# A hybrid decoder layer on eight cores: SiLU from its own activation table outside attention, PSUM banks lent between tiles, a plan with slack, and a staged front

## The chip, the cores and the metric

The kernel runs on one Trainium2 chip, on 8 cores, each of which computes one sequence of the batch with the same program; the cores exchange nothing. A core has five engines that run their own instruction streams in order and wait for each other by semaphores: TensorE (PE, matmuls into eight PSUM banks 0 to 7), VectorE (DVE), ScalarE (ACT, activation functions from tables), GpSimd (POOL, which here also issues the weight transfers) and SyncE (SP, which issues transfers of x and of the output). The metric is the device time of the slowest core in microseconds (us).

## What is computed

Per sequence x has 2048 tokens of 1024 channels. Three sub-layers follow each other, each with a residual: a half-step feed-forward block, a token mixing, and a second half-step feed-forward block.

```python
def swiglu(h, w1, w3, w2):
    return (jax.nn.silu(h @ w1) * (h @ w3)) @ w2          # 1024 -> 2816 -> 1024

x = x + 0.5 * swiglu(rms_norm(x, ffn1_norm), ffn1_w1, ffn1_w3, ffn1_w2)
z = rms_norm(x, mix_norm) @ w_in
q, k, v, qi, ki, wi, u, g_attn, g_pool = split(z)          # q, k with norm and rope; qi, ki with rope
score[t, s] = sum_h wi[t, h] * relu(qi[t, h] . ki[s])      # causal; 256 best keys per query are kept
y_attn = softmax attention of q over the kept keys         # 8 heads, one shared k and v
y_pool = linear(trailing mean of u over 2, 4, 8, 16 tokens - u)
merged = sigmoid(g_attn) * (y_attn @ proj_attn) + sigmoid(g_pool) * (y_pool @ proj_pool)
x = x + merged @ w_out
x = x + 0.5 * swiglu(rms_norm(x, ffn2_norm), ffn2_w1, ffn2_w3, ffn2_w2)
```

## The kernel before

**Tiling.** The tokens form 4 chunks of 512 and 16 query tiles of 128. A feed-forward block is one chunk through one of the two feed-forward layers; eight blocks run in the order of `BLOCKS`, the first layer's chunks 0, 1, 2 first, then both layers mixed. A block has 22 *units*: for each, eight matmuls u1 (weights w1) and eight u3 (w3) of 512 columns in banks 0 to 2, which rotate. ScalarE evicts u1 as tanh(h/2) (`th`, L749); VectorE makes th = (th + 1) * u1 (L952), which frees the bank of u1, and then gT = th * u3 (L959), which frees the bank of u3. So SiLU is made from tanh, and a factor 2 is taken back by 0.25 at the block's end. After the 22 units come 8 x 22 down matmuls (`d`, L539) and the residual (L967).

**Token mixing.** For each chunk: squares on ScalarE (`ms`, `fs` for the feed-forward norm), their sum on GpSimd, sums over channels and 1/rms by two small matmul steps, and the normed activations on VectorE (`mt`, `ft`: L979, L948, in two halves of four operations). Then keys and values (`kv`, `kd1`, `kd2`, `kt`), index queries (`i0` to `i2`), queries (`q0` to `q3`), pooling (`p0` to `p2`). For each query tile: scores (`sc`: two matmuls into two banks, two relus on ScalarE into one of two R buffers, L828, and two accumulating steps on VectorE, L1091 and L1094); a bracket (`br`) and a search of 16 bisections for the threshold of the 256 best keys (`cn`: 11 on ScalarE, L837 to L841, 5 on VectorE, L1124 to L1130); the mask (`mk`), its transposes (`mx`); then per 128 keys q.k in two banks (`qk`), exp on ScalarE (L855, L856), the mask's product on VectorE (L1151), and p.v into banks 6 and 7 (`pv`, L670); at the tile's end (`fin`) the row sums are copied by ScalarE, a reciprocal (L1157) and two products (L1162) follow on VectorE. At a chunk's end the gates, projections and w_out (`ga`, `pa`, `gp`, `pp`, `wo`).

**Banks.** Banks 0 to 2 belong to the feed-forward groups, 3 to 5 are a ring (`RING`) for all steps of the mixing, 6 and 7 hold the attention output.

**Order.** `make_plan` writes one list, `PLAN`. It keeps eleven threads of steps (`makers`, by rank), each with what a step needs, what each engine spends on it (`parts`, by hand-set prices) and how many ring banks it takes; it repeatedly takes the step that TensorE would wait for least. All five engines walk this one list and issue their part of each step, so each engine's order is fixed, and a late result holds up what stands behind it on its engine. Sine and cosine tables for rope (`tab`, L890 to L932) are one step of the plan, 23 instructions in a row on VectorE. The weights of a unit come by one transfer each (`lw`, L1210, L1213), four slots ahead; x by four transfers a chunk (`xl`, L1334).

Of the kernel before, what the change touches and what calls it, by code (L numbers as in the profile page):

```python
# [16 lines left out]
NT = 16  # L17
NF = 22
EPS = 1e-6
NIT = 16  # L20
# [44 lines left out]
def make_plan():  # L65
# [4 lines left out]
    bank_free = {b: 0.0 for b in RING}  # L70
    order = []
    MM = 0.22

# [11 lines left out]
    def ffn():  # L85
        for i in range(FW_SLOTS):
            yield load_fw(i)
        for fb in range(8):
            for f in range(NF):
                n = 22 * fb + f  # L90
                for half in range(2):
                    need = [("lw", 33 * fb + f)]
                    if f == 0:
                        need += [("ft", fb, half)]
                    if half == 0 and n:
                        need += [("u3", n - 1, 0)]
                    parts = [("pe", 4 * MM)] + ([("act", 0.6), ("dve", 0.72)] if half else [])
                    yield need, ("u1", n, half), parts, None
                for half in range(2):
                    parts = [("pe", 4 * MM)] + ([("dve", 0.72)] if half else [])  # L100
                    yield [], ("u3", n, half), parts, None
# [3 lines left out]
            for dj in range(8):  # L105
                for g, (f0, f1) in enumerate(DOWN):
# [4 lines left out]
                    if g == 0 and dj >= 2:  # L111
                        need += [("d", fb, dj - 2, 5)]
# [8 lines left out]
    def ffn_norm():  # L121
        for fb, (k, c) in enumerate(BLOCKS):
            for j in range(8):
                need = [("wo", c, j)] if k else [("xl", c)]
                yield need, ("fs", fb, j), [("act", 0.62)] + ([("pool", 1.3)] if j else []), None
            yield [("fs", fb, 7)], ("fr", fb), [("pe", 1.0), ("dve", 0.3), ("pool", 1.1)], ((1, RING), 1)
            yield [("fr", fb)], ("fb", fb), [("pe", 1.5), ("act", 0.62)], ((1, RING), 1)
            for half in range(2):
                need = [("fb", fb)] + ([("u3", 22 * fb - 1, 1)] if fb else [])
                yield need, ("ft", fb, half), [("dve", 2.9)], None  # L130

    def mix_in():
        yield [("u3", 4, 1)], ("tab",), [("dve", 16.0), ("act", 3.0)], None
        yield [], ("xl", 1), [], None
        for j in range(MW_SLOTS):
            yield load_mix(j)
        for c in range(4):
# [5 lines left out]
            for half in range(2):  # L143
                need = [("mb", c)] + ([("wo", c - 2, 7)] if c >= 2 else [])
                yield need, ("mt", c, half), [("dve", 2.9)], None
# [4 lines left out]
            for tl in range(4):  # L150
                t = 4 * c + tl
                yield [("mt", c, 1), ("lm", LOAD_AT[0, c])], ("kv", t), [("pe", 0.9), ("act", 0.4)], ((1, RING), 1)
            yield from next_mix(0, c)
            yield [("kv", 4 * c + 3)], ("kd1", c), [("dve", 1.0), ("pool", 1.0)], None
            yield [("kd1", c)], ("kd2", c), [("dve", 5.0)], None
            yield [("kd2", c)], ("kt", c), [("pe", 0.6), ("act", 1.2)], ((1, RING), 1)
            for tl in range(4):
# [3 lines left out]
                yield [("i0", t)], ("i1", t), [("dve", 2.7)], None  # L161
                yield [("i1", t)] + ([("tile", t - Q_RING)] if t >= Q_RING else []), ("i2", t), [("pe", 0.35), ("act", 0.6)], ((1, RING), 1)
# [31 lines left out]
    def scores():  # L194
        no = 0
        for t in range(NT):
            c = t // 4
            for (j, s0, n) in score_units(t):
# [4 lines left out]
                yield need, ("sc", no), [("pe", 0.08 + MM * us), ("act", 0.36 + 0.9 * us), ("dve", 0.34 + 1.1 * us)], ((2, RING), 1)  # L203
# [3 lines left out]
    def search():  # L207
        for t in range(NT):
            span = (t + 1) * 128
            yield [("tile", t)], ("br", t), [("dve", span * 0.0021 + 1.4 if t >= 2 else 0.2)], None  # L210
# [1236 lines left out]
```

## Time and profile before

| | |
|---|---|
| median of 3 runs | 1959.51 us (1888.57 to 2009.38) |
| profiled execution, its own time | 1891.32 us |
| its span (slowest core) | 1889.8 us |
| spans of the eight cores | 1878.7 to 1889.8 us |
| mean granted TensorE clock of that core | 0.925 of full speed |
| PE busy | 1575.2 us (83%) |
| DVE busy | 1137.3 us (60%) |
| ACT busy | 932.7 us (49%) |
| POOL busy | 543.4 us (29%) |
| chain that ended last, by engine | PE 48%, DVE 20%, ACT 12%, issue 10%, DMA 5%, POOL 4% |

The profiler records one execution. A busy share is an average over stages with different limits, so the stages are looked at apart. "Idle before" an instruction is the time in which its engine had nothing to do ahead of it, with the releaser, the instruction of another engine that ended this wait. Idle time counts on the engine that others wait for; on an engine with time to spare it costs nothing. The granted clock of TensorE has two levels, 1.2 and 2.4 GHz; 1.00 in a row of stages is 2.4 GHz throughout.

### The profile page before, as it was taken

The numbers are of one execution on the slowest core, as the hardware profiler recorded it, in microseconds if no ns is written. First come the engines' busy times: TensorE is split into PE (matmuls) and PEld (weight loads), VectorE is DVE, ScalarE is ACT, GpSimd is POOL, SyncE is SP. The second block draws the span as 40 slices with busy tenths as digits, with TensorE's granted clock in tenths as the row PEclk, the third lists the DMA queues.
The fourth block names the chain that finished last, engine by engine and source line by source line (L and its number), as shares of the span: only waits on it lengthen the run. The fifth ranks groups of instructions, "written<-read, shape, count | busy, mean of one in ns | idle before, by whom it ended". The sixth has DMA issues, their size and how long they took to land.

```text
span 1889.8 us, 25974 instructions; the slowest of 8 cores (1878.7 to 1889.8 us)
## 1 busy us (share of the span) xinstructions
PE 1575.2 (83%) x7128; PEld 657.9 (35%) x7128; DVE 1137.3 (60%) x1786; ACT 932.7 (49%) x1736; POOL 543.4 (29%) x698
## 2 busy tenths in 40 slices
PE   3699788898899786876998899878977988678798
PEld 1244333343333333322343334323323333213343
DVE  1432578557766666686768666886656777432331
ACT  1211344554566655546677674456476777632110
POOL 3313424333322334423223332322223210003211
PEclk9899999989999898888999999898998999859899
DMA  6899657793769646446876577355783565708397
GB/s 150 132 140 174 133 89 110 137 187 68 123 120 155 103 83 132 76 82 119 165 126 111 99 140 140 60 91 105 143 162 60 95 110 97 162 9 136 61 152 155
DMA packets 63354, 221.69 MB, mean 117 GB/s; under 512 B 7152, under 2 KB 7408, under 8 KB 63216
## 3 DMA queue, kind: packets, MB, share of 16 engines
q0 software_dynamic: 53712, 186.34, 60.1%
q1 hardware_dynamic: 9504, 33.70, 5.3%
q8 instruction: 63, 1.03, 0.2%
q14 instruction: 75, 0.61, 0.1%
HBM read 389.55 MB, written 16.78 MB: 215 GB/s over the span
## 4 chain that ended last, share of the span: by engine, by line
PE 48%; DVE 20%; ACT 12%; issue 10%; DMA 5%; POOL 4%; DVEq 1%; ACTq 0%; SPq 0%; POOLq 0%
PE pp L539 10%; PE pp L523 10%; PE pp L511 10%; ACT maskb L837 4%; PE pp L680 4%; DVE sc L1094 3%; PE pp L592 2%; DVE rcp L1157 2%; PE pp L697 2%; DMA fw<-ffn_down 2%; DMA xs<-x 2%; PE pp L660 2%; DVE maskb L1124 2%; ACT R L828 2%; PE pp L670 2%
## 5 line engine op out<-in xcount | busy, mean ns | idle before, releaser
L523 PE MATMUL pp<-hT,fw 128*128 128x512 bf16 x1408 | 363.1, 397 | 75.8 <-DVE th L952 75.5
L511 PE MATMUL pp<-hT,fw 128*128 128x512 bf16 x1408 | 364.3, 398 | 30.8 <-DVE gT L959 15.6
L539 PE MATMUL pp<-gT,fw 128*128 128x512 bf16 x1408 | 336.4, 391 | 17.8 <-DVE gT L959 10.1
L828 ACT ACTIVATE R<-pp,wabs 128x512 f32<-128x512 f32 (+3 forms) x320 | 186.9, 620 | 180.4 <-DVE sc L1094 81.6
L1094 DVE SCALAR_TENSOR_TENSOR sc<-R,wsgn,sc 128x512 f32<-128x512 f32 (+3 forms) x280 | 217.3, 776 | 73.2 <-ACT R L828 54.7
L837 ACT ACTIVATE maskb<-sc,sm 128x384 bf16<-128x384 f32 (+13 forms) x154 | 201.0, 1305 | 45.9 <-DVE sm L1130 44.0
L1210 POOL DMA_DIRECT2D fw<-ffn_up x176 | 98.0, 557 | 434.2 <-PE pp L523 392.3
L523 PEld LDWEIGHTS pp<-hT,fw 128*128 128x128 bf16 x1408 | 135.0, 101 | 252.0 <-issue 120.7
L749 ACT ACTIVATE th<-pp 128x512 f32<-128x512 f32 x176 | 104.4, 594 | 239.2 <-PE pp L511 238.7
L952 DVE SCALAR_TENSOR_TENSOR th<-th,pp 128x512 f32<-128x512 f32 x176 | 120.4, 684 | 148.5 <-ACT th L749 147.9
L511 PEld LDWEIGHTS pp<-hT,fw 128*128 128x128 bf16 x1408 | 136.3, 101 | 208.8 <-issue 73.1
L539 PEld LDWEIGHTS pp<-gT,fw 128*128 128x128 bf16 x1408 | 135.7, 100 | 193.4 <-issue 51.6
L1151 DVE TENSOR_TENSOR E<-E,mT 128x1024 bf16<-128x1024 bf16 x136 | 99.9, 739 | 132.5 <-ACT E L856 132.1
L959 DVE TENSOR_TENSOR gT<-th,pp 128x512 bf16<-128x512 f32 x176 | 120.5, 684 | 46.3 <-PE pp L523 42.6
L1233 POOL DMA_DIRECT2D mw<-mix_w x108 | 59.4, 553 | 249.4 <-PE pp L697 148.5
L680 PE MATMUL pp<-hTc,mw 128*128 128x512 bf16 x512 | 125.7, 390 | 4.0 <-DMA mw<-mix_w 3.2
L855 ACT ACTIVATE E<-pp 128x512 bf16<-128x512 f32 x136 | 80.3, 590 | 68.1 <-PE pp L661 67.8
L1213 POOL DMA_DIRECT2D fw<-ffn_down x88 | 48.5, 552 | 225.1 <-PE pp L539 127.1
L1124 DVE TENSOR_SCALAR_CACHE_REDUCE maskb<-sc,sm 128x384 bf16<-128x384 f32 (+13 forms) x70 | 103.1, 1473 | 13.4 <-ACT sm L841 13.4
L670 PE MATMUL pp<-E,vaug 128*128 128x512 bf16 x272 | 91.0, 421 | 5.8 <-DVE E L1151 4.0
L967 DVE SCALAR_TENSOR_TENSOR xs<-pp,xs 128x512 f32<-128x512 f32 x64 | 43.9, 687 | 80.7 <-PE pp L539 80.5
L1239 POOL TENSOR_TENSOR nacc<-nacc,nsq 128x512 f32<-128x512 f32 x56 | 73.3, 1308 | 64.4 <-ACT nsq L738 60.8
(166 smaller groups left out, 2002.0 us busy)
## 6 DMA issues: line engine op xcount, KB each, us to landing
fw<-ffn_up POOLq DMA_DIRECT2D x176, 512.0 KB, 6.6
fw<-ffn_down POOLq DMA_DIRECT2D x88, 512.0 KB, 7.0
mw<-mix_w POOLq DMA_DIRECT2D x64, 384.0 KB, 6.3
mw<-mix_w POOLq DMA_DIRECT2D x40, 512.0 KB, 7.2
xs<-x SPq DMA_DIRECT2D x32, 512.0 KB, 9.4
x<-xs SPq DMA_DIRECT2D x16, 512.0 KB, 8.8
out<-xs SPq DMA_DIRECT2D x16, 512.0 KB, 5.5
mw<-mix_w POOLq DMA_DIRECT2D x4, 400.0 KB, 6.3
```

Of the source, the lines that this page charges most:

```text
L511: mm = e.matmul(bank(b), lhsT=wv[:, c, :], rhs=hT[:, c, :], start=c == 0, stop=c == 7)
L523: mm = e.matmul(bank(b), lhsT=wv[:, c, :], rhs=hT[:, c, :], start=c == 0, stop=c == 7)
L539: mm = e.matmul(bank(b), lhsT=fslot[i % FW_SLOTS][:, q % 16 * 128:q % 16 * 128 + 128], rhs=gT[:, f, :], start=f == 0, stop=f == 21)
L670: mm = e.matmul(bank(6 + hp), lhsT=vaug[:, jj, hp * 64:hp * 64 + 128], rhs=E[no % 2][:, hp * 512:hp * 512 + 512], start=jj == 0, stop=jj == t)
L680: mm = e.matmul(bank(b), lhsT=wv[:, c, :], rhs=hTc[m // 8 % 2][:, c, :], start=c == 0, stop=c == 7)
L749: e.activation(out=th[n % 2], in_=bank(b), func=AF.Tanh, scale=0.5).then_inc(a_th, 1)
L828: e.activation(out=Rr[hp][:, 0:n], in_=bank(b, n), func=AF.Relu, scale=wabs[:, t, 2 * j + hp:2 * j + hp + 1]).then_inc(a_s, 1)
L837: e.activation(out=maskb[:, 0:span], in_=sc[t % 2][:, 0:span], func=AF.Sign, scale=-1.0, bias=mid, accum_out=cnta).then_inc(a_cnt, 1)
L952: e.scalar_tensor_tensor(out=th[n % 2], in0=th[n % 2], scalar=1.0, in1=bank((52 * (n // 22) + 2 * (n % 22)) % 3), op0=ALU.add, op1=ALU.mul ...
L959: e.tensor_tensor(out=gT[:, n % 22, :], in0=th[n % 2], in1=bank((52 * (n // 22) + 2 * (n % 22) + 1) % 3), op=ALU.mult).then_inc(v_g, 1)
L1094: e.scalar_tensor_tensor(out=scv, in0=Rr[hp][:, 0:n], scalar=wsgn[:, t, h:h + 1], in1=scv, op0=ALU.mult, op1=ALU.add).then_inc(v_s, 1)
L1124: e.tensor_scalar(out=maskb[:, 0:span], in0=sc[t % 2][:, 0:span], scalar1=mid, scalar2=None, op0=ALU.is_ge, op1=ALU.add, accum_out=cnt).th ...
```

## The change

- **SiLU.** Where the plan says so (`SILU[n]`), a unit's ScalarE step uses the function Silu in place of Tanh, the VectorE step th falls away, and gT becomes 2 * th * u3. In the compiled program a table load stands at each turn between Silu and Exp and nowhere else but at the start. The plan keeps which table stands, charges 1.3 us for a change, and returns to Silu once 6 us have gone by since the last step of q.k; in between it uses Tanh as before. The result is 22, 18, 19, 12, 11, 15, 4 and 22 units with Silu in the eight blocks, 123 of 176. There are 36 such turns.
- **Banks.** From a tile's `fin` to the next tile's first `qk` the ring may also take banks 6 and 7.
- **Plan.** Steps whose last part is not on TensorE end 0.3 us later in the plan (`SLACK`; not for the search). The units wait in the plan for their banks as they do in the program. Long VectorE steps are cut so that others can come between: `ft` and `mt` into eight, `kd2` into three, `i1`, `br` and `fin` into two. Prices are changed a little.
- **R.** Three buffers in place of two.
- **Front.** The sums of squares of the first block are on VectorE, no longer on GpSimd. The tables' 21 steps are spread over units. The load of the second chunk of x waits for unit 14, and the second weight transfer for the second quarter of x. The four first loads of mixing weights come later.
- **vaug** (values with ones between for the row sums): ones are set once, and each value is stored once, not twice.

```diff
+    SLACK = 0.3
 ...
-                    if half == 0 and n:
-                        need += [("u3", n - 1, 0)]
-                    parts = [("pe", 4 * MM)] + ([("act", 0.6), ("dve", 0.72)] if half else [])
+                    if half == 0 and n >= 2:
+                        need += [("u3", n - 2, 1)]
+                    parts = [("pe", 4 * MM)] + ([("silu", 0.6)] if half else [])
 ...
-            for half in range(2):
-                need = [("fb", fb)] + ([("u3", 22 * fb - 1, 1)] if fb else [])
-                yield need, ("ft", fb, half), [("dve", 2.9)], None
+            for j in range(8):
+                need = [("fb", fb)] + ([("u3", 22 * fb - 1, 1)] if fb else [])
+                yield need, ("ft", fb, j), [("dve", 0.73)], None
 ...
-        yield [("u3", 4, 1)], ("tab",), [("dve", 16.0), ("act", 3.0)], None
-        yield [], ("xl", 1), [], None
+        for i in range(21):
+            yield [("u3", 3 + i // 2, 1)], ("tab", i), [("dve", 0.8)], None
+        yield [], ("tab", 21), [("act", 3.8)], None
+        yield [("u3", 15, 1)], ("xl", 1), [], None
 ...
-            need = [("pv", e - 1)] + ([("pa", 2 * t - 1)] if t and t % 4 == 0 else [])
-            yield need, ("fin", t), [("act", 1.2), ("dve", 4.9)], None
+            yield [("pv", e - 1)], ("fin", t, 0), [("act", 1.2), ("dve", 3.4)], None
+            yield ([("pa", 2 * t - 1)] if t and t % 4 == 0 else []), ("fin", t), [("dve", 1.5)], None
 ...
-                b = tuple(sorted(sorted(banks[0][1], key=lambda z: max(bank_free[z], held.get(z, 0.0)))[:banks[0][0]]))
+                ring = banks[0][1] + (() if attending else (6, 7))
+                b = tuple(sorted(sorted(ring, key=lambda z: max(bank_free[z], held.get(z, 0.0)))[:banks[0][0]]))
 ...
+        if parts and parts[-1][0] == "silu":
+            if table == "exp" and now - since > 6.0:
+                table = "silu"
+                free["act"] += 1.3
+            silu[what[1]] = table == "silu"
+            parts = parts[:-1] + [("act", 0.6)] + ([] if table == "silu" else [("dve", 0.72)])
 ...
+        if parts and parts[-1][0] != "pe" and what[0] not in ("cn", "br"):
+            when += SLACK
+            for z in b:
+                bank_free[z] += SLACK
 ...
-                        busy[b] = (v_u, n + 1)
+                        busy[b] = (a_th, n + 1) if SILU[n] else (v_u, n + 1 - sum(SILU[m] for m in range(n)))
 ...
+                    if SILU[n]:
+                        e.activation(out=th[n % 2], in_=bank(b), func=AF.Silu).then_inc(a_th, 1)
+                    else:
+                        e.activation(out=th[n % 2], in_=bank(b), func=AF.Tanh, scale=0.5).then_inc(a_th, 1)
 ...
-                        if no >= 1:
-                            e.wait_ge(v_s, 2 * no - 1 + hp)
-                        e.activation(out=Rr[hp][:, 0:n], in_=bank(b, n), func=AF.Relu, scale=wabs[:, t, 2 * j + hp:2 * j + hp + 1]).then_inc(a_s, 1)
+                        r = 2 * no + hp
+                        if r >= 3:
+                            e.wait_ge(v_s, r - 2)
+                        e.activation(out=Rr[r % 3][:, 0:n], in_=bank(b, n), func=AF.Relu, scale=wabs[:, t, 2 * j + hp:2 * j + hp + 1]).then_inc(a_s, 1)
 ...
+                elif kind == "fs" and step[1] == 0 and step[2]:
+                    j = step[2]
+                    e.wait_ge(a_fsq, j + 1)
+                    if j >= 2:
+                        e.wait_ge(v_fa, j - 1)
+                    e.tensor_tensor(out=nacc, in0=nacc, in1=nsq[j % 2], op=ALU.add).then_inc(v_fa, 1)
 ...
+                    if SILU[n]:
+                        e.wait_ge(a_th, n + 1)
+                        e.scalar_tensor_tensor(out=gT[:, n % 22, :], in0=th[n % 2], scalar=2.0, in1=u3, op0=ALU.mult, op1=ALU.mult).then_inc(v_g, 1)
 ...
+                    if i == 1:
+                        e.wait_ge(d_x[1], 16)
 ...
-                    if ch >= 2:
+                    if ch == 1:
+                        e.wait_ge(v_g, 14)
+                    else:
```

**Three places in the order.** First VectorE in the first block, around the sine tables (sc and sinT are tables in work, gT the product of a unit). Before, from the fifth unit's gT on:

```order
L959 TENSOR_TENSOR gT<-th,pp 128x512
L890 CAST sc<-sc 128x16
L896 TENSOR_TENSOR sc<-sc,cst_sb 128x512
L900 TENSOR_SCALAR sinT<-sc 128x512
L903 TENSOR_SCALAR sc<-sinT 128x512
L906 CAST sc<-sc 128x512
L909 CAST sc<-sc 128x512
L912 SCALAR_TENSOR_TENSOR sinT<-sc,sinT 128x512
```

The block goes on for sixteen more rows to the small product `bsc`, and only then th and gT of the next unit follow. Now, from the first step on sinT (L1004 is gT):

```order
L947 TENSOR_SCALAR sinT<-sc 128x512
L1004 SCALAR_TENSOR_TENSOR gT<-th,pp 128x512
L949 TENSOR_SCALAR sc<-sinT 128x512
L951 CAST sc<-sc 128x512
L1004 SCALAR_TENSOR_TENSOR gT<-th,pp 128x512
L953 CAST sc<-sc 128x512
L955 SCALAR_TENSOR_TENSOR sinT<-sc,sinT 128x512
L1004 SCALAR_TENSOR_TENSOR gT<-th,pp 128x512
L957 TENSOR_SCALAR sc<-sinT 128x512
L959 TENSOR_TENSOR sinT<-sinT,sc 128x512
```

No th stands between any more, and after every gT come two steps of the tables.

Second ScalarE around the first keys of attention (mT is the transposed mask, E the exponentials, R the relu evictions, th the eviction of u1). Before:

```order
L849 ACTIVATE mT<-pp 128x128
L855 ACTIVATE E<-pp 128x512
L856 ACTIVATE E<-pp 128x512
L790 ACTIVATE qiT<-pp 128x512
L749 ACTIVATE th<-pp 128x512
L828 ACTIVATE R<-pp,wabs 128x256 x4
L784 ACTIVATE scr<-pp 128x512
L828 ACTIVATE R<-pp,wabs 128x256 x2
```

Now (L787 is the Silu of a unit, L789 its Tanh, L896 and L897 the exponentials):

```order
L890 ACTIVATE mT<-pp 128x128
L787 ACTIVATE th<-pp 128x512
L896 ACTIVATE E<-pp 128x512
L897 ACTIVATE E<-pp 128x512
L789 ACTIVATE th<-pp 128x512
L830 ACTIVATE qiT<-pp 128x512
L903 ACTIVATE rcp<-pp 64x512
L904 ACTIVATE rcp<-pp 64x512
L869 ACTIVATE R<-pp,wabs 128x384 x2
L787 ACTIVATE th<-pp 128x512
```

A Silu now stands right ahead of the exponentials and another one six rows behind them, so the table changes ahead of L896 and again ahead of the second L787.

Third TensorE between the last keys of tile 14 (E with vaug) and the transposes of tile 15's mask (ident with maskb); gT with fw are down matmuls of the seventh block. Before:

```order
L539 MATMUL pp<-gT,fw 128x512 x4
L670 MATMUL pp<-E,vaug 128x512 x2
L539 MATMUL pp<-gT,fw 128x512 x18
L670 MATMUL pp<-E,vaug 128x512 x2
L539 MATMUL pp<-gT,fw 128x512 x14
L649 MATMUL pp<-ident,maskb 128x128 x16
L660 MATMUL pp<-qT,kT 128x512
L661 MATMUL pp<-qT,kT 128x512
```

Now:

```order
L707 MATMUL pp<-E,vaug 128x512 x2
L575 MATMUL pp<-gT,fw 128x512 x14
L707 MATMUL pp<-E,vaug 128x512 x2
L575 MATMUL pp<-gT,fw 128x512 x110
L685 MATMUL pp<-ident,maskb 128x128 x16
L575 MATMUL pp<-gT,fw 128x512 x8
L696 MATMUL pp<-qT,kT 128x512
L697 MATMUL pp<-qT,kT 128x512
```

The down matmuls ahead of the mask are 110 where they were 14, and some stand behind it as well.

## Rows read from the trace of the kernel before

**Rows 1.** Stages: length; busy us of PE, PEld, DVE, ACT, POOL; PEclk; DMA.

```profile
0.00:80.00 80.00, 39.16 (x158) 18.26 (x159) 27.81 (x50) 12.77 (x21) 20.32 (x34) 0.94 0.82 153
80.00:335.00 255.00, 215.94 (x1007) 95.79 (x1006) 141.57 (x227) 77.49 (x153) 89.68 (x107) 0.94 0.76 127
335.00:1000.00 665.00, 558.21 (x2567) 234.04 (x2565) 445.95 (x745) 378.94 (x759) 220.06 (x275) 0.92 0.66 120
1000.00:1630.00 630.00, 548.27 (x2502) 221.84 (x2503) 438.73 (x655) 406.24 (x708) 168.36 (x219) 0.94 0.62 109
1630.00:1770.00 140.00, 98.87 (x377) 36.70 (x375) 47.46 (x62) 44.12 (x75) 29.58 (x34) 0.76 0.42 83
```

**Rows 2.** Waits of TensorE: waiter and releaser; total us, times, longest.

```profile
PE pp L523 <- DVE th L952: 75.5, 22, 11.4
...
PE pp L638 <- ACT R L828: 21.9, 16, 5.4
...
PE pp L511 <- DVE gT L959: 15.6, 11, 5.8
PE pp L660 <- ACT R L828: 15.6, 9, 6.0
...
PE pp L539 <- DVE gT L959: 10.1, 6, 3.6
```

**Rows 3.** Timeline of the start: start, us, instruction, idle before it.

```profile
3.85 3.30 SPq L1334 DMA_DIRECT2D xs<-x  x4
...
19.62 1.15 ACT L738 ACTIVATE nsq<-xs 128x512 f32<-128x512 f32 x2 [4.15 <-DMA xs<-x]
20.45 2.66 POOL L1239 TENSOR_TENSOR nacc<-nacc,nsq 128x512 f32<-128x512 f32 x2 [2.63 <-ACT nsq L738]
...
23.27 1.84 PE L486 MATMUL pp<-onesf,nacc 128*128 128x1 f32 x8 [23.27 <-POOL nacc L1239]
```

**Rows 4.** Timeline around the sine tables: VectorE's first and last, TensorE.

```profile
54.59 0.27 DVE L890 CAST sc<-sc 128x16 f32<-128x16 int32 x1
...
57.10 1.89 PE L511 MATMUL pp<-hT,fw 128*128 128x512 bf16 x8
...
67.68 0.15 DVE L932 TENSOR_TENSOR bsc<-cst_sb 128x4 f32<-128x4 f32 x1
...
70.43 3.42 PE L523 MATMUL pp<-hT,fw 128*128 128x512 bf16 x8 [11.43 <-DVE th L952]
```

**Rows 5.** Timeline ahead of the mask of tile 15, TensorE.

```profile
1646.81 1.87 PE L649 MATMUL pp<-ident,maskb 128*128 128x128 bf16 x16 [12.88 <-DVE maskb L1143]
```

**Rows 6.** Timeline around a stall of TensorE in the middle.

```profile
717.37 0.60 ACT L749 ACTIVATE th<-pp 128x512 f32<-128x512 f32 x1
717.44 3.35 DVE L1157 RECIPROCAL rcp<-rcp 128x512 f32<-128x512 f32 x1 [5.67 <-ACT rcp L863]
...
722.32 0.69 DVE L952 SCALAR_TENSOR_TENSOR th<-th,pp 128x512 f32<-128x512 f32 x1
...
723.16 3.57 PE L523 MATMUL pp<-hT,fw 128*128 128x512 bf16 x8 [8.84 <-DVE th L952]
```

**Rows 7.** Instructions by line, VectorE: count; busy us, mean ns; idle before.

```profile
L952 DVE SCALAR_TENSOR_TENSOR th<-th,pp 128x512 f32<-128x512 f32 x176 | 120.4, 684 | 148.5 <-ACT th L749 147.9 <-issue 0.2
```

**Rows 8.** DMA issues of the page: xcount, KB each, median us to landing.

```profile
xs<-x SPq DMA_DIRECT2D x32, 512.0 KB, 9.4
...
out<-xs SPq DMA_DIRECT2D x16, 512.0 KB, 5.5
```

**Rows 9.** Timeline around a stall behind a relu eviction.

```profile
809.77 1.26 ACT L828 ACTIVATE R<-pp,wabs 128x512 f32<-128x512 f32 x2 [3.51 <-DVE sc L1094]
...
810.70 0.58 PE L660 MATMUL pp<-qT,kT 64*128 64x512 bf16 x1 [5.95 <-ACT R L828]
```

**Rows 10.** Timeline of the one table load inside the kernel, ScalarE.

```profile
243.52 1.28 ACT L855 ACT_TABLE_LOAD   x1 [0.45 <-PE pp L661]
244.81 0.60 ACT L855 ACTIVATE E<-pp 128x512 bf16<-128x512 f32 x1
```

More of the change, by code:

```diff
@@ L269, in make_plan @@
     done["xl", 0] = 12.0
+    table, since = "silu", 0.0
+    silu = {}
     makers = [scores, mix_q, search, mix_in, ffn_norm, merge, attend_qk, attend_pv, mask_turn, mix_pool, ffn]
@@ L303, in make_plan @@
         need, what, parts, banks = th[1]
+        if what[0] == "qk":
+            attending.add(next(t for t in range(NT) if what[1] < keys_before(t + 1)))
+            if table != "exp":
+                free["act"] += 1.3
+            table, since = "exp", now
+        if parts and parts[-1][0] == "silu":
+            if table == "exp" and now - since > 6.0:
+                table = "silu"
+                free["act"] += 1.3
+            silu[what[1]] = table == "silu"
+            parts = parts[:-1] + [("act", 0.6)] + ([] if table == "silu" else [("dve", 0.72)])
         when = at
@@ L310, in make_plan @@
                     bank_free[z] = when
+        if parts and parts[-1][0] != "pe" and what[0] not in ("cn", "br"):
+            when += SLACK
+            for z in b:
+                bank_free[z] += SLACK
         done[what] = when
+        if what[0] == "fin" and len(what) == 2:
+            attending.discard(what[1])
+            bank_free[6] = bank_free[7] = when
         if what[0] == "lw":
-            done[what] = when + 8.0
+            done[what] = when + (8.0 if what[1] >= FW_SLOTS else 16.0)
         if what[0] == "lm":
@@ L856, in scalar @@
                     e.activation(out=E[no % 2][:, 512:1024], in_=bank(b1), func=AF.Exp, scale=0.125).then_inc(a_e, 1)
-                elif kind == "fin":
+                elif kind == "fin" and step[2:] == (0,):
                     t = step[1]
@@ L939, in vector @@
                 elif kind == "ft":
-                    fb, half = step[1:]
+                    fb, j = step[1:]
                     k, ch = BLOCKS[fb]
@@ L944, in vector @@
                         e.wait_ge(d_cst, 16)
-                    elif half == 0:
+                    elif j == 0:
                         e.wait_ge(p_h3, 22 * fb)
-                    for j in range(4 * half, 4 * half + 4):
-                        e.scalar_tensor_tensor(out=hT[:, j, :], in0=x_part(k, ch, j), scalar=gcol[:, 2 * k, j:j + 1], in1=nrb, op0=ALU.mult, op1=ALU.mult).then_inc(v_fh, 1)
-                elif kind == "u1" and step[2] == 1:
+                    e.scalar_tensor_tensor(out=hT[:, j, :], in0=x_part(k, ch, j), scalar=gcol[:, 2 * k, j:j + 1], in1=nrb, op0=ALU.mult, op1=ALU.mult).then_inc(v_fh, 1)
+                elif kind == "u1" and step[2] == 1 and not SILU[step[1]]:
                     n = step[1]
```

304 lines of the change are left out of this document (161 added, 143 removed).

## The prediction

> **What bounds the kernel now.** I read the busy time by stage first [rows 1]. The idle time of TensorE is the width of a stage less its busy time: 80.00 - 39.16 = 40.8 us up to 80 us, 39.1 up to 335, 106.8 up to 1000, 81.7 up to 1630, and 41.1 of the 140 us up to 1770, where the last tile of attention stands almost alone. In the long middle no engine is full: from 1000 to 1630 TensorE is busy 548 of 630 us, VectorE 439, ScalarE 406. So the idle time is latency: a short result of another engine comes late because that engine works its instructions in order.
>
> The waits of TensorE name those results [rows 2]. The largest, 75.5 us in 22 waits, is for the step th on VectorE, which frees a PSUM bank of the feed-forward groups. Then come waits for relu evictions R (the two largest rows, 21.9 + 15.6 = 37.5 us) and for gT (15.6 + 10.1 = 25.7 us). Three single stalls stand out in the timeline: 23.27 us at the start [rows 3], 11.43 us at 70.43 behind the sine tables [rows 4], and 12.88 us at 1646.81 ahead of the last tile's mask [rows 5].
>
> A stall also lowers the granted clock. At 57.10 eight matmuls of 512 columns take 1.89 us; the eight after the stall of 11.43 us take 3.42 [rows 4], the eight after one of 8.84 us take 3.57 [rows 6]: the first after a pause run at about half the pace, at 1.2 instead of 2.4 GHz. So a long stall that goes gives back 3.42 - 1.89 = 1.5 us beside itself.
>
> **The change part by part.** The sum is made against the profiled execution, 1891.32 us (span 1889.8). The three runs shown have a median of 1959.51 and lie between 1888.57 and 2009.38; the profiled one stands with the fastest, and the forecast is for executions like it.
>
> *Front.* Before, the last two squares begin when the last x arrives, at 19.62; GpSimd adds them by 20.45 + 2.66 = 23.11, and TensorE starts at 23.27 [rows 3]. On VectorE the last add can start when the last square ends, 19.62 + 1.15 = 20.77, and takes about 0.68 us, by the row of that size [rows 7]: 21.45, so 1.7 us earlier. The four transfers of the next chunk, issued at 3.85 right behind the first four [rows 3], are put off to after unit 14, and three weight transfers to after the second quarter of x. How much sooner x then lands no row shows. Lower bound: nothing. Upper: if the twelve transfers under way share evenly, the four that go take a third of 19.62 - 3.85 = 15.8 us, 5.3 us. Loads of x land 9.4 us after their issue, stores of the same size at the end 5.5 [rows 8]; that difference, 3.9, is my value. Front: -5.6 us (bounds -1.7 and -7).
>
> *Sine tables.* A block of 23 instructions from 54.59 to 67.83 stood in one piece on VectorE [rows 4]. Now two of its steps of 0.4 to 0.7 us follow each gT. A unit of two groups takes TensorE about 2 x 1.89 us, and gT and two steps fill about 2.1 of it, so TensorE's work hides them; without that cover the 11.4 us are back. The stall goes with its slow group: -11.4 - 1.5 = -12.9 us. The two sines stand between SiLUs with no load of their own.
>
> *Last tile.* In the new order 110 down matmuls stand between the last keys of tile 14 and the mask of tile 15, in place of 14. At 1.89/8 = 0.24 us each they cover up to 26 us, twice the stall of 12.88 us [rows 5]. But they help only if the search of tile 15, a chain on ScalarE and VectorE, starts earlier by what was taken out ahead of it. Bounds 0 and -12.9; nearer to the upper, since these matmuls no longer stand between tile 14's keys: -10.
>
> *SiLU.* 123 of the 176 units use the SiLU table: 59 of 66 in the first three blocks, 42 of 88 in the next four, all 22 in the last. Each loses one VectorE step of 684 ns [rows 7], 84 us in all, and its bank is free when ScalarE has read it. The worth is in the th waits: 75.5 less 11.4 is 64.1 us. The stall at 723.16 shows how much was VectorE's doing: ScalarE had th ready at 717.37 + 0.60 = 717.97, and VectorE began its step only at 722.32, behind a reciprocal of 3.35 us and the products after it [rows 6]. So 4.35 of the 8.84 us were VectorE's and 4.49 ScalarE's own lateness, which SiLU does not cure. Half of 64.1, less what stays in the 46 middle units with tanh, plus what the split steps (fin, keys, norm) give there: 40%, -26 us (bounds 0 and -64).
>
> *Third R buffer and lent banks.* At 809.77 ScalarE had waited 3.51 us for VectorE to read R, and TensorE lost 5.95 us behind it [rows 9]. A third buffer lets one more relu go ahead. The lent banks add little: 86 of the 620 steps that take a bank from the ring get 6 or 7. Two fifths of 37.5: -15 (bounds 0 and -37.5).
>
> *gT and the finer steps.* The gT waits come from the same long VectorE steps. A third of 25.7: -8 (bounds 0 and -25.7). The plan's slack of 0.3 us adds no instruction; it puts matmuls behind results of other engines, and its effect is in these three terms.
>
> *Clock.* Ten removed stalls at 1.5 us: -15 (bounds 0, and 22 x 1.5 = -33 for all waits of the first row).
>
> *Table loads.* The compiled program holds 37 loads in place of 2, one more at each turn between Exp and SiLU. A load takes 1.28 us [rows 10]: 36 x 1.28 = 46 us of ScalarE. Part falls into its idle time, 630 - 406 us in the late stage [rows 1]; queued behind a load are the exponentials that TensorE waits for. A third is exposed: +15 (bounds 0 and +46).
>
> In the trace the load ran from 243.52 to 244.80 and the exponential began at 244.81, with no further delay [rows 10]. The Trainium skill, page "ScalarE: Activation LUTs", section "What ACT_TABLE_LOAD costs", adds some 1380 ns of drain, 2.66 us a switch, and its section "Table sets: the hidden batching unit" says to finish the calls of one set before the next, which speaks against 36 turns. By the page a third of 36 x 2.66 would be an estimated +32, and the sum 17 us higher; the row here shows no drain.
>
> What else VectorE gains and loses (seven adds at the start, one memset for four, four copies fewer) lies in its idle time; uncovered it would be a few microseconds. Sum: -5.6 - 12.9 - 10 - 26 - 15 - 8 - 15 + 15 = -77.5; 1891.3 - 77.5 = 1813.8, say 1814 us.
>
> **The rivals.** *The stalls move on.* A wait taken away at one step returns at the next result, such as the squares that wait for GpSimd's sums, and only front and tables stay, beside the loads: 1891.3 - 5.6 - 12.9 + 15 = 1888 us. For it: half of the stall at 723.16 was ScalarE's lateness. Against: the plan now prices loads, sums and slack. *The waits go with their cause.* Two thirds of the th, R and gT waits (127.3 us) vanish, -85, with the upper ends at the front and the last tile, -7 - 12.9 - 12.9, the clock at -25 and the loads at +5: 1891.3 - 137.8 = 1754 us. For it: most long VectorE blocks are split or moved. Against: a reciprocal stays 3.35 us long. *The loads decide (slower).* Each of the 36 loads stands ahead of an exponential or a SiLU that TensorE needs, stops it for 1.28 us and costs a slow group, 1.5 us: 36 x 2.8 = 101 us, against front and tables alone: 1891.3 - 18.5 + 101 = 1974 us. It decides (over 2% slower, 1929 us) from (1929 - 1873)/36 = 1.6 us a load. For it: the turns stand where ScalarE is busiest. Against: matmuls are queued between, and the plan charges each turn.
>
> *The change doesn't do what it says*, in part: banks are rarely lent, and SiLU takes only half of the middle. That is in the forecast; if R gains nothing it is 1829 us.
>
> **How the numbers follow.** Forecast (its own range 1780 to 1850, the th and R terms and the clock halved or raised by half): 0.57. Waits go: 0.13. Stalls move on: 0.22. Loads decide: 0.08. The range 1745 to 1895 leaves out the last, a third of the one before and the lower end of the second, together 2 in 10. A measurement here tells about 2% from no change, so faster is below 1853.5 us and slower above 1929: faster 0.57 + 0.13 = 0.70, within 2% 0.22, slower 0.08.
>
> **What would show it.** Right: the first group of the first block some 6 us earlier; no stall near 70 us; waits for VectorE's th at 40 us or less; R waits down by two fifths; 37 loads, mostly in ScalarE's waits; VectorE busy some 80 us less; the last mask's stall below 5 us. Wrong: waits for ScalarE's th as long as those for VectorE's before; TensorE's idle sum still near 300 us; slow groups behind table loads.

## The result and the profile after

Runs of the changed kernel took 1835.58, 1837.33 and 1838.91 us, runs of the kernel before beside them 1888.57 and 1887.74: a ratio of 0.9731 with a 95% interval of 0.9702 to 0.9759. The change is faster by 2.4 to 3.0%. The profiled execution took 1835.58 us (span 1832.9), 55.7 us less than the one of before; the forecast was 77.5 us less. In some executions, whatever the kernel, the cores of one half of the chip ran at a lower granted clock and took longer (2017.21 us here, with cores 0 to 3 at 0.79; the 1959.51 and 2009.38 of before are left out like it), so the experiments below are compared by the slowest of cores 0 to 3, as a median over the executions in which these four were not slowed: **1833 us for the changed kernel** (1831 to 1836, three executions) and **1888 for the kernel before** (1887 to 1890 in five series).

The stages of the changed kernel, in the columns of [rows 1]:

```profile
0.00:80.00 80.00, 53.95 (x232) 25.33 (x233) 30.42 (x53) 14.24 (x23) 11.46 (x27) 1.00 0.77 131
80.00:335.00 255.00, 212.16 (x974) 93.55 (x972) 122.42 (x211) 91.97 (x186) 91.54 (x111) 0.92 0.76 137
335.00:1000.00 665.00, 578.12 (x2734) 247.20 (x2733) 438.03 (x722) 411.46 (x791) 236.25 (x293) 0.95 0.70 126
1000.00:1630.00 630.00, 531.39 (x2398) 210.85 (x2396) 415.67 (x613) 424.61 (x725) 150.78 (x199) 0.92 0.58 108
1630.00:1770.00 140.00, 122.12 (x533) 54.85 (x532) 37.83 (x52) 26.30 (x43) 37.04 (x48) 0.91 0.62 104
```

Up to 80 us TensorE is idle 26.05 us where it was 40.84: the stall behind the tables is gone, and of the one at the start 19.89 us are left. From 80 to 335 it is idle 42.8 us where it was 39.1: there the kernel loses again. The middle stage gains 20 us, the next loses 17 and the last gains 23, each with other work in it, since all of it starts earlier.

TensorE's waits, in the form of [rows 2]:

```profile
PE pp L674 <- ACT R L869: 22.4, 16, 2.8
PE pp L522 <- DVE nacc L976: 19.9, 1, 19.9
PE pp L696 <- ACT E L897: 19.2, 21, 4.5
PE pp L547 <- DMA fw<-ffn_up: 16.6, 3, 7.5
PE pp L707 <- DVE E L1207: 16.1, 22, 3.1
PE pp L636 <- DVE scr L1096: 14.4, 6, 6.0
PE pp L696 <- ACT R L869: 13.8, 8, 4.5
PE pp L575 <- DVE gT L1004: 12.0, 4, 6.0
PE pp L674 <- ACT E L897: 12.0, 6, 3.2
...
PE pp L559 <- ACT th L787: 11.2, 2, 7.9
...
PE pp L559 <- DVE th L995: 5.1, 4, 2.2
...
PE pp L685 <- DVE maskb L1199: 1.7, 3, 0.7
```

The th waits are down from 75.5 to 11.2 + 5.1 = 16.3 us, the mask waits from 14.7 to 1.7. But the two largest rows for R have 36.2 us together and had 37.5, and other rows have grown: weights of u1 that arrive late (16.6 us, 0.2 before), the mask's products behind the exponentials (16.1, 4.0 before) and the score matmuls' waits for exponentials (12.0, 3.0 before).

The start, in the form of [rows 3]:

```profile
17.46 1.15 ACT L775 ACTIVATE nsq<-xs 128x512 f32<-128x512 f32 x2 [1.44 <-DMA xs<-x]
...
18.26 1.49 DVE L976 TENSOR_TENSOR nacc<-nacc,nsq 128x512 f32<-128x512 f32 x2 [1.10 <-ACT nsq L775]
...
19.89 1.84 PE L522 MATMUL pp<-onesf,nacc 128*128 128x1 f32 x8 [19.89 <-DVE nacc L976]
```

TensorE starts 3.4 us earlier, not 5.6: x lands 2.2 us earlier where 3.9 was taken, and the sums on VectorE give 1.2 where 1.7 was. The block of [rows 4] and its stall are gone.

### The profile page after: what moved, and what is told of

Read it like the earlier page. It is cut to its first block, busy times and chain, and to the rows that moved or that the text cites. A ratio compares the mean times of both kernels' runs of the same rounds, so it can differ in the third digit from the quotient of the medians.

```text
span 1832.9 us, 25889 instructions; the slowest of 8 cores (1817.2 to 1832.9 us)
## 1 busy us (share of the span) xinstructions
PE 1555.5 (85%) x7128; PEld 657.5 (36%) x7128; DVE 1054.0 (58%) x1663; ACT 972.2 (53%) x1771; POOL 533.9 (29%) x691
## 4 chain that ended last, share of the span: by engine, by line
PE 52%; DVE 15%; ACT 13%; issue 10%; DMA 6%; POOL 3%; DVEq 1%; ACTq 0%; SPq 0%; POOLq 0%
PE pp L575 11%; PE pp L547 11%; PE pp L559 10%; PE pp L717 5%; ACT maskb L878 4%; PE pp L628 2%; PE pp L734 2%; PE pp L747 2%; DMA fw<-ffn_up 2%; DVE sc L1146 2%; PE pp L707 2%; DMA xs<-x 2%; ACT R L869 2%; PE pp L696 2%; PE pp L674 2%
## 5 line engine op out<-in xcount | busy, mean ns | idle before, releaser
L547 PE MATMUL pp<-hT,fw 128*128 128x512 bf16 x1408 | 360.0, 395 | 45.9 <-DMA fw<-ffn_up 16.6
L559 PE MATMUL pp<-hT,fw 128*128 128x512 bf16 x1408 | 354.5, 390 | 16.3 <-ACT th L787 11.2
L1146 DVE SCALAR_TENSOR_TENSOR sc<-R,wsgn,sc 128x512 f32<-128x512 f32 (+3 forms) x280 | 208.6, 751 | 64.3 <-ACT R L869 45.2
L1004 DVE SCALAR_TENSOR_TENSOR gT<-th,pp 128x512 bf16<-128x512 f32 x123 | 84.0, 686 | 174.6 <-PE pp L559 147.0
L787 ACT ACTIVATE th<-pp 128x512 f32<-128x512 f32 x123 | 73.1, 595 | 179.3 <-PE pp L547 176.8
L717 PE MATMUL pp<-hTc,mw 128*128 128x512 bf16 x512 | 129.6, 399 | 4.1 <-DMA mw<-mix_w 1.9
L896 ACT ACTIVATE E<-pp 128x512 bf16<-128x512 f32 x136 | 80.3, 591 | 49.4 <-PE pp L697 48.8
L707 PE MATMUL pp<-E,vaug 128*128 128x512 bf16 x272 | 89.9, 416 | 19.0 <-DVE E L1207 16.1
L674 PE MATMUL pp<-kiT,qiT 64*128 64x512 bf16 (+3 forms) x160 | 58.0, 372 | 44.7 <-ACT R L869 22.4
L696 PE MATMUL pp<-qT,kT 64*128 64x512 bf16 x136 | 55.5, 414 | 37.2 <-ACT E L897 19.2
```

The lines of the kernel that those rows point to most:

```text
L547: mm = e.matmul(bank(b), lhsT=wv[:, c, :], rhs=hT[:, c, :], start=c == 0, stop=c == 7)
L559: mm = e.matmul(bank(b), lhsT=wv[:, c, :], rhs=hT[:, c, :], start=c == 0, stop=c == 7)
L674: e.matmul(bank(b0, n), lhsT=qiTr[0:64, t % Q_RING, j, :], rhs=kiT2[0:64, s0:s0 + n], start=True, stop=True)
L707: mm = e.matmul(bank(6 + hp), lhsT=vaug[:, 2 * jj + 1 - hp:2 * jj + 3 - hp, :].rearrange("p b d -> p (b d)"), rhs=E[no % 2][:, hp * 512:hp ...
L717: mm = e.matmul(bank(b), lhsT=wv[:, c, :], rhs=hTc[m // 8 % 2][:, c, :], start=c == 0, stop=c == 7)
L1146: e.scalar_tensor_tensor(out=scv, in0=R, scalar=wsgn[:, t, h:h + 1], in1=scv, op0=ALU.mult, op1=ALU.add).then_inc(v_s, 1)
```

## Experiments

The expectations name the slowest of all eight cores, where the changed kernel has 1837 us; the measured times are those of cores 0 to 3, against 1833 and 1888. Differences below some 4 us aren't told apart. "Order kept" means that the plan's order of work stays; "planned anew" means that the planner, `make_plan`, made another one, which by itself can move the time. The rows of waits are those of the slowest of these four cores, and for the kernel before those of [rows 2].

**Third R buffer.** Taken out of the change (`e2_two_R`), added alone to the kernel before (`f1_before_R`, the same lines the other way; the new layout of vaug comes with it, to make room). The edit, shortened:

```
-  if r >= 3: e.wait_ge(v_s, r - 2)      Rr[r % 3]
+  if r >= 2: e.wait_ge(v_s, r - 1)      Rr[r % 2]
```

> The changed kernel in its own order, with two R buffers in place of three. The forecast gave this part with the lent banks 15 us: 1837 + 15 = 1852 us. The changed trace shows TensorE waiting 36.2 us for R where it waited 37.5 before, so the rival is that the third buffer is worth nothing: 1837 +- 4 us.

> The kernel before in its own order, with a third R buffer (and the ones and values laid out as in the change, which pays for the space). The run with two buffers in the changed kernel was 32 us slower than the change; if the parts add up, this one is 32 us faster than before: 1889 - 32 = 1857 us. The forecast's term, nearly all of it R: 1889 - 15 = 1874 us. If the buffer only pays in the new order, where ScalarE's relus are let run ahead: 1884 to 1889 us.

Measured: 1866 without it in the change (33 us slower), 1867 with it in the kernel before (22 us faster). Both lie outside what the forecast's term gave (1852, 1874). So it is worth 22 to 33 us, the lower figure with what the layout of vaug saves, and the nearly equal R waits before and after were misleading. The view by line says what it does. Columns: count, busy us, mean ns, idle time of ScalarE ahead of these relus and what ended it. The kernel before:

```profile
L828 ACT ACTIVATE R<-pp,wabs 128x512 f32<-128x512 f32 (+3 forms) x320 | 186.9, 620 | 180.4 <-DVE sc L1094 81.6 <-PE pp L639 64.4 <-DVE sc L1091 33.2
```

The changed kernel:

```profile
L869 ACT ACTIVATE R<-pp,wabs 128x512 f32<-128x512 f32 (+3 forms) x320 | 183.7, 620 | 146.7 <-PE pp L675 67.6 <-DVE sc L1146 58.8 <-DVE sc L1143 19.7
```

The changed kernel with two buffers, and its largest wait of TensorE:

```profile
L869 ACT ACTIVATE R<-pp,wabs 128x512 f32<-128x512 f32 (+3 forms) x320 | 187.6, 621 | 179.6 <-DVE sc L1146 101.6 <-PE pp L675 49.8 <-DVE sc L1143 27.2
```

```profile
PE pp L696 <- ACT R L869: 35.0, 11, 7.7
PE pp L674 <- ACT R L869: 27.3, 23, 2.6
```

ScalarE waits for VectorE to read R 81.6 + 33.2 = 114.8 us before, 78.5 after, and 128.8 in the change with two buffers. A fourth buffer was tried in bfloat16, which rounds R:

> The changed kernel in its own order with four R buffers in bfloat16 in place of three in float32 (there is no room for a fourth of the old size; the scores lose precision by it, so the selection of keys may change). ScalarE still waits 78.5 us for VectorE to read R in the changed trace, where it waited 114.8 before. If a fourth buffer pays as the third did (36 us less waiting there, 25 to 32 us of the whole), in proportion: 1837 - 17 = 1820 us. If three cover the lateness of VectorE: 1833 to 1839 us.

```profile
L869 ACT ACTIVATE R<-pp,wabs 128x512 bf16<-128x512 f32 (+3 forms) x320 | 180.2, 620 | 80.9 <-PE pp L675 75.3 <-DVE sc L1146 5.4
```

Measured: 1820 us, 13 us below the change. That wait of ScalarE is down to 5.4 us, so four buffers cover VectorE's lateness and three don't. With float32 there is no room for it.

**SiLU and its loads.** All units back to tanh, order kept (`e1_all_tanh`); and SiLU's dataflow without its table (`e3_no_loads`: tanh stands where SiLU should, so the output is not the layer's). The edits, shortened:

```
+  SILU = {n: False for n in SILU}                                  (e1)
-  e.activation(out=th[n % 2], in_=bank(b), func=AF.Silu)           (e3)
+  e.activation(out=th[n % 2], in_=bank(b), func=AF.Tanh, scale=0.5)
```

> The changed kernel in its own order of work, but every unit takes the tanh step again (123 extra VectorE steps of about 0.69 us, no table loads but two). The forecast's terms: the 26 us of th waits come back and the 15 us of exposed loads go, so 1837 + 11 = 1848 us. Rival, the stalls moved on: the changed trace has 48 us less waiting for th than before (64.1 to 16.3), but other waits grew by as much, so little comes back, and 1837 - 15 to 1837 + 5 us. Rival, VectorE's relief is what paid and the loads are hidden: 1837 + 48 = 1885 us.

> The changed kernel with tanh(h/2) written by ScalarE where SiLU stands, and nothing else changed: the output is not the FFN's, the instructions and the order are the same, but Exp and Tanh lie in one table, so the 35 further loads (35 x 1.28 = 45 us of ScalarE) go. The forecast (a third exposed): 1837 - 15 = 1822 us. Loads all hidden: 1837 us. Each exposed and with a slow group behind: 1837 - 101 = 1736 us.

Measured: 1858 and 1818.5 us. The loads cost 1832.9 - 1818.5 = 14.4 us, 0.41 us each for 35 (37 in place of 2; the forecast counted 36). It shows mostly in one wait: that for E (all rows of TensorE's waits that name E) is 49.9 us in the change and 35.5 without loads, as much less, and over the eight cores 47.3 to 51.2 against 35.5 to 37.7. Its largest row was 19.2 us and is, without loads:

```profile
PE pp L696 <- ACT E L897: 12.9, 17, 3.4
```

A load of the change, with the exponential that waits behind it:

```profile
387.47 1.28 ACT L896 ACT_TABLE_LOAD   x1 [0.61 <-PE pp L697]
388.77 0.60 ACT L896 ACTIVATE E<-pp 128x512 bf16<-128x512 f32 x1
```

Without its loads SiLU is worth 1858.1 - 1818.5 = 39.6 us, with them 25. With tanh in all units the waits for th are 31.3 us in this order, nearly all in one row, where the change has 16.3 and the kernel without loads 13.2:

```profile
PE pp L560 <- DVE th L996: 31.0, 13, 6.3
```

Units in short runs back to tanh, on top of `h2_early_pace1` (further down):

> As the run before it, in the same order, but runs of one or two SiLU units between exponentials take tanh again: 16 loads fewer, 12 VectorE steps more. At 13.5 us for 35 loads (0.39 us each) and 36 us for 123 units (0.29 each): 6.2 - 3.5 = 3 us faster than the run before it. If short runs are worth as much as long ones and loads in idle time cost nothing: 2 to 4 us slower.

Measured: 1836 us against 1833. The saving of 16 loads pays no more than 12 VectorE steps cost; nothing is told apart.

**The rest, and the sum in steps.** Planned anew with SiLU, lent banks, slack and the third buffer taken out (`f3_rest`); then with the buffer (`f4_rest_R`):

> The changed kernel planned anew without SiLU, without lent banks, without slack, and with two R buffers: only the staged front, the spread tables, the shared ones and the finer VectorE steps are left of the change. If the parts add up, those taken out one by one (23, 32 and 22 us) leave 1837 + 77 = 1914 us, 25 us slower than before. By the forecast's terms for front, tables, last tile and half of the finer steps (5.6 + 12.9 + 10 + 4, and three slow groups of 1.5): 1889 - 37 = 1852 us. By what the changed trace shows for the front (3.4) with tables and the last tile alone, 1889 - 28 = 1861 us, and then the parts overlap: one taken out costs more than it gives alone.

> As the run before it, but with three R buffers (planned in the same way, since the plan does not count R buffers: the order is the same). The difference of the two is the worth of the third buffer in an order without SiLU, slack and lent banks: 32 us if it adds to the rest, 15 by the forecast, below 5 if it needs the others.

Measured: 1881 and 1854 us. The steps are 1888.7 - 7.6 (front, tables, finer steps, last tile) = 1881.1; - 26.8 (third buffer) = 1854.3; - 21.4 (SiLU, lent banks, slack) = 1832.9. The second step compares two kernels in one order; the first and the third compare plans as well. The first is the surprise, as 1881 is none of the three times expected. TensorE's waits, each summed over all rows of the view that name it (R before: the two of [rows 2], 5.2, 3.9, 2.9 and smaller ones):

```
us of TensorE's waits   before   rest   rest + R   change   change, 2 R
for R                     52.1   65.0       35.0     37.9          69.2
for th                    75.5   31.0       32.7     16.3          10.5
for gT                    25.7   19.2       23.7     30.6          28.5
for E, E times mask       29.2   42.2       47.2     49.9          43.0
for weights (DMA)         11.1   25.3       28.8     26.0          25.3
for scr                   29.5   33.6       31.9     41.9          47.6
for the mask              14.7    4.0        4.2      1.7           3.2
all                      306.5  302.6      280.6    272.0         298.2
```

On the eight cores of one execution of the change the rows for R, gT, E and scr agree within 4 us; those for th (9 to 18 us) and for weights (16 to 26) are looser.

In the rest, 44.5 us of th, 10.7 of mask and 6.5 of gT waits are gone, 61.7 us, and the sum has fallen by 3.9: R has 12.9 us more, E 13.0, the weights 14.2, and smaller rows make up the remainder. The two largest rows for R in the rest, 50.7 us where the kernel before has 37.5:

```profile
PE pp L691 <- ACT R L864: 26.7, 9, 6.7
PE pp L669 <- ACT R L864: 24.0, 23, 2.6
```

The buffer then takes 30 of the 65 us for R, and the time follows.

The change planned anew without its slack (`f2_no_slack`):

> The changed kernel planned anew with a slack of zero. The forecast has no term of its own for the slack and places its effect in th, R and gT. If slack is what keeps TensorE from stopping at short results: 1837 + 15 us or more, with more waits below 2 us. If it only pushes waits from one place to another: 1837 +- 8 us, as a new plan alone gives.

Measured: 1830 us. The slack is worth nothing that can be told.

**Lent banks.** Planned anew without them (`e4_no_lent`); their 86 steps forced to ring banks, order kept (`k1_ring_kept`); lent, but without SiLU and slack (`k3_R_lent`). The edit of the first:

```
-  ring = banks[0][1] + (() if attending else (6, 7))
+  ring = banks[0][1]
```

> The changed kernel, planned anew with the ring of three banks alone (no output bank is lent). The forecast puts most of its 15 us on R and little on the lent banks: 1837 + 3 us. Rival, the lent banks are what let TensorE run ahead between tiles: 1837 + 15 us or more. A new plan alone may move the time either way by some us.

> The changed kernel in its own order: the 86 steps that borrow an output bank take the ring bank used longest ago instead, and nothing else moves. The run planned anew without lent banks was 23 us slower. If the banks themselves are worth that: 1837 + 23 = 1860 us, the loss seen as waits for R and E. If that loss came from the new order and the 86 borrowed banks are worth little, as the forecast took them: 1837 + 3, at most 1845 us.

> The changed kernel planned anew without SiLU and without slack, with three R buffers and lent banks. Without the lent banks this was 1857 us. If the banks are worth 22 us by themselves: 1835 us, and SiLU then adds nothing to them. If SiLU, with its loads, is worth the 23 us that the run with tanh in the kept order lost: 1860 us, and the banks pay only beside SiLU. Both in halves: 1846 us.

Measured: 1858, 1905 and 1852 us; the 1905 lie far above both times expected. In this order the banks can't be missed (72 us, with 15.4 us more waiting for E and 22.6 for R), and without them the planner finds an order that loses 25 us. Without SiLU they gain 2 us (1852 against 1854), which can't be told from nothing, but that plan has one long stall of its own:

```profile
PE pp L669 <- DVE xs L1237: 15.9, 1, 15.9
```

So lending is worth between nothing that can be told and 25 us; how much is the plan's luck stays open.

**Does a stall removed early reach the end?** The tables' steps in one block again, order kept (`k2_tab_block`):

> The changed kernel in its own order, with the 21 VectorE steps of the sine tables in one block, as before, behind the fourth gT. The forecast's term: a stall of about 11.4 us and a slow group of 1.5 come back and stay: 1837 + 12.9 = 1850 us. If an early stall is made good later (TensorE would have waited for something else): 1837 to 1842 us.

Measured: 1852 us, 19 us slower than the change. Its stall, on core 3:

```profile
53.41 1.89 PE L563 MATMUL pp<-hT,fw 128*128 128x512 bf16 x8
64.07 3.57 PE L551 MATMUL pp<-hT,fw 128*128 128x512 bf16 x8 [8.77 <-DVE gT L1008]
67.43 2.44 PE L563 MATMUL pp<-hT,fw 128*128 128x512 bf16 x8
```

It is 8.77 us with 1.7 + 0.55 us of slow groups behind it. TensorE's matmuls stand in the same order in both kernels, so they can be compared one by one: as means over the three of cores 0 to 3 in which every matmul is recorded, those of `k2_tab_block` start 10.8 us later behind the stall, 8.5 to 12.2 us later from 80 to 1000 us and 15 at the end. So where the order stays, this early stall was not made good later; the 4 us and more that the end has on top of it are not explained. That a new order around it gives such a gain back is argued from this, not shown; one place was tried. In the change the second chunk's x is fetched at 82.91 us, and its eight squares stand in one piece on ScalarE ahead of the last unit's SiLU, the later ones each waiting for GpSimd's sum. ScalarE's timeline, and TensorE's behind it:

```profile
109.19 0.62 ACT L775 ACTIVATE nacc<-xs 128x512 f32<-128x512 f32 x1
109.70 1.14 ACT L775 ACTIVATE nsq<-xs 128x512 f32<-128x512 f32 x2
111.83 0.63 ACT L775 ACTIVATE nsq<-xs 128x512 f32<-128x512 f32 x1 [0.99 <-POOL nacc L1300]
...
118.00 0.58 ACT L787 ACTIVATE th<-pp 128x512 f32<-128x512 f32 x1
```

```profile
119.72 1.86 PE L575 MATMUL pp<-gT,fw 128*128 128x512 bf16 x4 [6.00 <-DVE gT L1004]
```

One further need in the plan spreads them (`h1_pace1`, 39 steps move); `h2_early_pace1` also fetches that x earlier. The first edit:

```
-  need = [("wo", c, j)] if k else [("xl", c)]
+  need = ([("wo", c, j)] if k else [("xl", c)]) + ([("fs", fb, j - 2)] if fb == 1 and j >= 3 else [])
```

> The changed kernel, planned with one further need: for the second block, a square waits in the plan for the sum two before it, as it does on the chip. Only 39 of 2867 steps move, all near 110 us: the squares no longer stand in one piece ahead of the last unit's SiLU. In the changed trace that piece holds ScalarE for 9 us and TensorE loses 6.00 us at 119.72 with a slow group of 1.4 behind. If what is given back early stays given back: 1837 - 7 = 1830 us. If the saving is lost again at the next wait, as the front's and the tables' were: 1835 to 1839 us.

> As the run before it, and the second chunk's x is fetched a quarter at a time after units 4, 7, 10 and 13 in place of all at once after 14. In the changed trace those four transfers land some 26 us after their issue, the weights queue behind them (waits of 2.29 us at 98.06 and, with the sums late, 4.24 us at 163.51). If the late x is what took back the front's gain: 1837 - 7 - 6 = 1824 us. If the gain does not last: 1833 to 1839 us.

The wait of `h1_pace1` in that place:

```profile
113.83 3.40 PE L575 MATMUL pp<-gT,fw 128*128 128x512 bf16 x15 [1.22 <-DVE gT L1004]
```

Measured: 1833 us both. The stall of 6.00 us is down to 1.22, all waits of TensorE fall from 272.0 to 264.9 us in `h1_pace1` and its profiled span by 4.2 us, but over the runs no gain is told apart. This need for all squares, planned anew:

> The changed kernel planned anew with that need for all squares of both norms (2407 of 2867 steps move). ScalarE stood idle 11.4 and 24.0 us ahead of squares that waited for GpSimd's sums in the changed trace. If those waits hold up the steps queued behind them: 1837 - 15 = 1822 us. If a new plan only moves the stalls: 1837 +- 15 us with about the same sum of TensorE's waits (278 us).

Measured: 1857 us, 24 us slower. A plan made anew with a rule that is closer to the program can well be the worse one.

**Both small edits.** `k4_pace1_no_slack` and, as the same kernel again, `m2_pace1_no_slack`:

> The changed kernel with the squares of the second block paced in the plan and the slack at zero: the two single edits gave about 1833 and 1837 us. If they add up: 1833 us. If a new plan moves the stalls anyhow: 1828 to 1845 us.

> The changed kernel with the squares of the second block paced in the plan and the slack at zero, once more, since one die ran slower all through its first runs. On the four cores of the other die that kernel took 1819 us where the changed kernel takes 1833 and the kernel before 1888. If that holds: 1822 us, 14 us below the change. If it was that chip: 1830 to 1837 us.

Measured: 1819 and 1818 us, 14 to 15 us below the change and below the 1828 to 1845 expected; over all cores 0.9626 of before (interval 0.9578 to 0.9675). On cores 0 to 3 all twelve executions (1815 to 1822) lie below all of the change. The waits for R sum up to 29.5 us, those for E to 37.5 (37.9 and 49.9 in the change); its largest row for R, on core 2:

```profile
PE pp L674 <- ACT R L869: 18.7, 13, 2.8
```

The single edits gave 0 and 3 us, so most of it goes with the order that came of the two; which step of that order pays isn't shown.

## Why the prediction was right and wrong

The direction held, and 1837 us lies in the range. The size did not: 55.7 us came of 77.5 in the profiled execution, and 51 by the ratio of the runs. By the prediction's own terms (a figure in the right column that comes from a wait says how much of that wait went, not what the time gained):

| term | forecast | measured | by |
|---|---|---|---|
| front | -5.6 | -3.4 | TensorE's first matmul |
| sine tables | -12.9 | -19, of which 10.8 are the stall and its slow groups | `k2_tab_block` |
| last tile | -10 | -13.0 | mask waits, 14.7 to 1.7 |
| SiLU without loads | -26 | -39.6 | `e1_all_tanh` to `e3_no_loads` |
| table loads | +15 | +14.4 | `e3_no_loads` |
| third R buffer, lent banks | -15 | -22 to -33 the buffer, 0 to -25 the banks | `f1`, `f4`, `e2`; `k3`, `e4` |
| gT and finer steps | -8 | -6.5 in the rest, +4.9 in the whole | gT waits, 25.7 to 19.2 and to 30.6 |
| clock | -15 | -19.7 (-15.1 as a mean of eight cores) | TensorE busy, 1575.2 to 1555.5, as many matmuls |

**The step that failed** is the sum over front, tables, last tile and finer steps: 5.6 + 12.9 + 10 + 8 = 36.5 us, besides the clock's own term. Each stall was taken as time won, and nothing but the loads was let come back. Put together, these parts gave 7.6 us (`f3_rest`). The stalls did go, 61.7 us of waits for th, the mask and gT, and the tables' saving stays where the order is kept. But the plan was made anew around them, and in its order TensorE waits elsewhere: for R 65.0 us in place of 52.1, for E 42.2 in place of 29.2, for weights 25.3 in place of 11.1. That is what the rival "the stalls move on" said; as a forecast of the whole (1888 us) it was wrong, since it gave nothing to R and SiLU. Whether the new order makes these waits, or TensorE would meet them in any order that reaches them sooner, no run separates. And the 7.6 us are those of one plan: plans that differ in a small rule lie 10 to 25 us apart here, so the shortfall is shown for this plan and not for every one.

**Partly luck.** That the total came as near as it did is two errors against each other. The four parts gave 28.9 us less than their terms, and the 15 us for the clock have no step of their own, while the third buffer, SiLU with its loads and the lent banks gave 26.8 + 21.4 = 48.2 us (slack included) where their terms have 15 + 26 - 15 = 26.

**gT and the finer steps: near by themselves.** In the rest the gT waits are 6.5 us down. The other parts bring them back: the third buffer alone, in the order of before, has them at 31.0, and the whole change at 30.6. The term let no other part add to them.

**R buffer: mechanism right, base too small.** "Two fifths" was close: the buffer removes 41% of the R waits in the kernel before (52.1 to 30.8) and 46% in the rest (65.0 to 35.0). But the term took two rows, 37.5 us, and left out smaller rows worth 14.6, and it didn't ask what the other parts do to R. In the changed trace the R waits look almost untouched (37.9): the rest had raised them to 65.0, and the buffer took that off again. Comparing only before and after would have called it useless.

**SiLU: undersized, and partly for another reason.** Its term was a share of the th waits, 40% of 64.1 us. Of the 59.2 us by which these fell, 44.5 fell in the rest, where every unit takes tanh; 11.4 of these are the tables' stall. In the kept order, without loads, SiLU takes the th waits only from 29.8 to 14.7 us (here and in the rest of this paragraph `e1_all_tanh` and `e3_no_loads`, as means over eight cores). The other waits that fall with it are mostly for later results of VectorE, which is busy some 77 us less (1135.7 to 1059.0): scr from 42.8 to 37.9, gT from 30.9 to 27.3, the mask from 6.2 to 2.7. All waits fall by 25.2 us, and TensorE's matmuls take 8.7 us less (1560.1 to 1551.4). The term had no place for these. It also counted VectorE's own step of 0.69 us at 722.32 with ScalarE's lateness, though SiLU takes that step out.

**Table loads: held.** A third was taken as exposed, 14.4 of 35 x 1.28 = 45 us is 32%. The rival in which the loads decide needed 1.6 us a load; it is 0.41. The Trainium skill, page "ScalarE: Activation LUTs", section "What ACT_TABLE_LOAD costs", gives 1283 ns for the load, and the trace agrees (1.28 us); the drain of 1380 ns that it adds is not seen here, where the exponential starts 0.02 us behind the load at 387.47. The Trainium skill, same page, section "Table sets: the hidden batching unit", says to group the calls of one set before the next; that speaks against these 36 turns, and here they pay: 14.4 us of loads buy 39.6.

**Signs named ahead.** No stall near 70 us, waits for VectorE's th at 5.1 us where 40 or less was named (ScalarE's at 11.2), the mask's wait at 1.7, 37 loads, VectorE busy 1054.0 where it was 1137.3: these came as written. R waits down by two fifths and a first group 6 us earlier did not (27% and 3.4 us). TensorE's idle sum, 314.6 to 277.4, had "near 300" as the sign of a failure: it lies between, as the result does.

## What to carry to other kernels

Waits of an in-order engine did not add up here: where removing one changes the plan, take the parts out one by one and in steps, and read all rows that name a buffer, since a part can raise the very wait that another removes. Here a new order from the planner moved the time by 10 to 25 us with small edits to its rules, so try an edit in the kept order first, and then a few plans. Turns between two activation tables are to be priced by what they hold up, not by their number.

## What the runs showed beside that

VectorE's step that reads R takes 752 ns with a bfloat16 R and 751 with float32, as means over its four widths, and ScalarE's relu 620 either way: halving the operand gains room, not time. A sum of waits from one core is a coarse measure: over the eight cores of one execution of the change it lies between 259 and 274 us, so the 7.1 us by which `h1_pace1` has less are within that scatter. The four transfers of x issued at 82.91 landed 8.2 to 21.5 us later, among the weights' stream, and the five transfers of weights for u1 and u3 in that stretch (80 to 112 us) took a median of 12.2 us where it is 6.7 over the kernel.
